# Merge gates as seven half products of quarters, token-major, with the merged tile transposed for the output projection

**Trace summary.** The page is one execution under the profiler, slowest core; times in us unless marked ns, Lnnn a source line. Parts: engine busy times, 40 slices in busy tenths (PEclk is TensorE's granted clock), DMA queues, the critical chain, the costliest instruction groups (busy, mean ns, idle before and its releaser), DMA issues.

```text
span 1585.7 us, 22660 instructions
## 1 busy us (share of the span) xinstructions
PE 1324.9 (84%) x9349; PEld 864.4 (55%) x9349; DVE 307.5 (19%) x715; ACT 211.4 (13%) x391; POOL 27.0 (2%) x90
## 2 busy tenths in 40 slices
PE   9999999897667487669999999998957747757797
PEld 4688887564334254335456888865533424433443
DVE  4222011610100010100632220115110010010026
ACT  2311000221111000001213120002111000000011
POOL 2000000000000000000100000000000000000000
PEclk9999999998878798879999999999988888888999
DMA  9633465589999999999774234736999999999990
GB/s 317 254 110 125 138 277 226 212 347 424 426 426 425 421 424 425 426 426 418 262 272 159 107 133 160 303 122 273 423 427 424 425 425 423 425 427 424 426 400 27
DMA packets 105229, 503.93 MB, mean 318 GB/s; under 512 B 15155, under 2 KB 18245, under 8 KB 55109
## 3 DMA queue, kind: packets, MB, share of 16 engines
q1 hardware_dynamic: 104564, 501.85, 78.1%
q10 hardware_dynamic: 592, 1.06, 0.2%
HBM read 501.83 MB, written 1.05 MB: 317 GB/s over the span
## 4 chain that ended last, share of the span: by engine, by line
PE 59%; DMA 34%; DVE 3%; issue 2%; ACT 1%; SPq 1%; ACTq 0%; POOLq 0%; DVEq 0%; POOL 0%
DMA ring<-in_w_down 34%; PE ps L661 17%; PE ps L1101 10%; PE ps L731 6%; PE ps L974 5%; PE ps L676 5%; PE ps L1066 4%; PE ps L1051 3%; PE ps L1113 2%; SPq L498 1%; DMA ring<-in_w_in 1%; PE ps L714 1%; PE ps L1196 0%; PE ps L703 0%; PE ps L808 0%
## 5 line engine op out<-in xcount | busy, mean ns | idle before, releaser
L1101 PE MATMUL ps<-ring,pads 128*32 128x512 f32 x896 | 165.4, 798 | 191.5 <-DMA ring<-in_w_down 191.4
L661 PE MATMUL ps<-xT,ring 128*128 128x256 f32 x1280 | 279.2, 379 | 0.0
L661 PEld LDWEIGHTS ps<-xT,ring 128*128 128x128 f32 x1280 | 242.7, 190 | 33.6 <-issue 1.0
L1066 PE MATMUL ps<-scratch,pads 128*32 128x256 f32 x2304 | 227.1, 379 | 3.3 <-ACT pads L1364 3.3
L1101 PEld LDWEIGHTS ps<-ring,pads 128*32 128x32 f32 x896 | 43.1, 141 | 291.5 <-issue 291.5
L1066 PE MATMUL ps<-ring,pads 128*32 128x256 f32 x1792 | 171.8, 379 | 0.0
L1066 PEld LDWEIGHTS ps<-scratch,pads 128*32 128x32 f32 x2304 | 128.2, 110 | 45.6 <-issue 7.3
L1051 PEld LDWEIGHTS ps<-pads,xT 128*128 128x128 f32 x1024 | 125.0, 200 | 27.0 <-issue 27.0
L1051 PE MATMUL ps<-pads,xT 128*128 128x128 f32 x1024 | 126.2, 284 | 10.4 <-issue 10.2
L1066 PEld LDWEIGHTS ps<-ring,pads 128*32 128x32 f32 x1792 | 98.3, 110 | 46.2 <-issue 10.0
L1113 PE MATMUL ps<-mats,pads 128*128 128x512 f32 x256 | 118.4, 605 | 3.5 <-ACT mats L1376 3.5
(11 more groups left out here) (253 smaller groups left out, 851.0 us busy)
## 6 DMA issues: line engine op xcount, KB each, us to landing
ring<-in_w_down SPq DMA_DIRECT2D x112, 1024.0 KB, 22.3
scratch<-in_w_gate SPq DMA_DIRECT2D x80, 1024.0 KB, 25.8
scratch<-in_w_up SPq DMA_DIRECT2D x64, 1024.0 KB, 26.3
ring<-in_w_up SPq DMA_DIRECT2D x64, 1024.0 KB, 26.0
ring<-in_w_in SPq DMA_DIRECT2D x48, 1024.0 KB, 7.2
ring<-in_w_gate SPq DMA_DIRECT2D x48, 1024.0 KB, 25.8
x<-in_w_down SPq DMA_DIRECT2D x16, 1024.0 KB, 26.0
ring<-in_w_br SPq DMA_DIRECT2D x12, 1024.0 KB, 5.0
```

The costliest lines, as they stand in the source:

```text
L661: ins = mm(out[:, m * SEQ:m * SEQ + SEQ], w[k // per][:, k % per, m * 128:m * 128 + 128], rhs[:, k, :], start=(k == 0), stop=(k == nk - 1))
L1066: ins = mm(ps[32 * j:32 * j + 32, 2, i * 256:i * 256 + 256], xgT[:, k, 32 * j:32 * j + 32], w[j][:, k, :], start=(k == 0), stop=(k == K - 1))
L1101: ins = mm(ps[32 * j:32 * j + 32, n, :], hT[:, cc, 32 * j:32 * j + 32], w[j][:, cc, n * 512:n * 512 + 512], start=(cc == 0), stop=(cc == 1))
```

**Old kernel.**

| What | Value |
|---|---|
| Time, median of 3 runs | 1585.63 us (1583.61 to 1588.01) |
| The profiled execution's own time | 1587.4 us |
| Its span | 1585.7 us |
| TensorE busy | 1324.9 us (84%) |
| VectorE busy | 307.5 us (19%) |
| ScalarE busy | 211.4 us (13%) |
| Mean granted TensorE clock | 0.926 of full |
| Memory read | 501.83 MB, 317 GB/s over the span |
| Chain that ended last | PE 59%, DMA 34%, DVE 3% |

**Task.**

```python
for i in range(DEPTH):
    h = x @ w_in[i]
    (a_b, a_c, a_x, gq, gk, gv, g_lr, g_r, c_q, c_kv, k_rope, gt_a, gt_b, gt_c) = jnp.split(h, split_pts, axis=-1)
    y_a = short_gated_conv(a_b, a_c, a_x, w_conv[i])
    ...
    wb = w_br[i]
    merged = (jax.nn.sigmoid(gt_a) * (y_a @ wb[:SC_WIDTH])
              + jax.nn.sigmoid(gt_b) * (y_b @ wb[SC_WIDTH:SC_WIDTH + GLA_VW])
              + jax.nn.sigmoid(gt_c) * (y_c @ wb[SC_WIDTH + GLA_VW:]))
    x = layer_norm(DN_ALPHA * x + merged @ w_o[i], ln1_g[i], ln1_b[i])
    y_m = hier_moe(x, w_grp[i], b_grp[i], w_exp[i], b_exp[i], w_gate[i], w_up[i], w_down[i])
    x = layer_norm(DN_ALPHA * x + y_m, ln2_g[i], ln2_b[i])
    ...
```

**Patch.** A gate's product is split into quarters of x (two token tiles by two halves of K) and of the weight (two halves of K by two halves of the output channels), and computed with seven products of quarters in place of eight. VectorE makes four sums of x quarters once per layer and four sums of weight quarters per branch. The products are token-major: 128 tokens are the stationary operand, 512 weight columns the moving one. VectorE adds the products in SBUF on their way to the sigmoid. The branch products and `merged` are token-major too, so `merged` is transposed on TensorE and copied into `xT`, from which the output projection reads. The loads of the gate units come in another order, and the early scratch slots of the expert stage are now released by the last gate product of the last branch (b), as the weight sums lie there. The changes to plain names, semaphores and the scratch of ScalarE's squares are left out below.

```diff
-    for _h in range(2):
-        JOBS += [f"gate_{_b}{_h}", f"br_{_b}{_h}"]
-        if (_b, _h) == ("a", 0):
-            JOBS += ["ybT"]
-JOBS += ["wo00", "wo01", "wo10", "wo11", "x1T0_lo", "x1T0_hi", "none", "logit0", "x1T1_lo", "x1T1_hi", "none", "none",
+    JOBS += [f"gate_{_b}P", f"gate_{_b}Q", f"br_{_b}0", f"br_{_b}1"]
+    if _b == "a":
+        JOBS += ["ybT"]
+JOBS += ["mT0_lo", "mT0_hi", "mT1_lo", "mT1_hi", "wo00", "wo01", "wo10", "wo11", "x1T0_lo", "x1T0_hi", "none", "logit0", "x1T1_lo", "x1T1_hi", "none", "none",
...
-    for _h in range(2):
-        UNITS += [f"gate_{_b}{_h}0", f"gate_{_b}{_h}1", f"wbr_{_b}{_h}"]
+    UNITS += [f"gate_{_b}00", f"gate_{_b}10", f"gate_{_b}11", f"gate_{_b}01", f"wbr_{_b}0", f"wbr_{_b}1"]
...
-        gate = [[EARLY + j for j in range(4)], [r[6], LATE, r[7], r[8]]]
-        up = [[EARLY + 4, EARLY + 5, r[0], r[1]], [r[9], r[10], SIG, MERGED]]
+        gate = [[EARLY + j for j in range(4)], [r[6], LATE, SIG, MERGED]]
+        up = [[EARLY + 4, EARLY + 5, r[0], r[1]], [r[7], r[8], r[9], r[10]]]
...
-        merged = v2(oM, K, SEQ)
-        sig = [v2(oM + 2048, 4, SEQ), v2(oM + 3072, 4, SEQ)]
+        merged = v2(oM, T, D)
+        sig = v2(oM + 2048, T, 2, 512)
...
+        xs = [v2(oE + 512 * i, 4, 128) for i in range(2)] + [v2(oKt + 512 * i, 4, 128) for i in range(2)]
+        ws = {b: [v2(o, SLOT) for o in ((oM, oM + 2048, oL) if b == "a" else (oAc, oKr, oL))] for b in BRANCHES}
...
-                    sp.wait_ge(sig_used, 4 * L + 4)
+                    sp.wait_ge(sig_used, 6 * L + 6)
                 elif slot == MERGED:
-                    sp.wait_ge(ring_free, 1 + L * PER_LAYER + unit_pos("wo_3") + 1)
+                    wait_full(sp, "mT1_hi", L)
                 elif slot >= RING:
-                    reader = unit_pos("wbr_b1" if slot == LATE else "gate_c11")
+                    reader = unit_pos("wbr_b1" if slot == LATE else f"gate_{BRANCHES[-1]}01")
...
+                def product(out, lhsT, rhs, more=False, signal=True):
+                    for k in range(4):
+                        ins = mm(out, lhsT[:, k, :], rhs[:, k, :], start=(k == 0 and not more), stop=(k == 3),
+                                 skip_group_check=True)
+                        if k == 0:
+                            flush(ins)
+                    if signal:
+                        ins.then_inc(product_full, 1)
+                    return ins
+                def gate(n, b):
+                    g = 3 * L + n
+                    x11, x12 = xT[:, 0:4, 0:128], xT[:, 4:8, 0:128]
+                    x22 = xT[:, 4:8, 128:256]
+                    w11, w21, w22 = (unit(f"gate_{b}{i}", L).rearrange("p (k n) -> p k n", k=4) for i in ("00", "01", "11"))
+                    t1, t2, t4 = (t_.rearrange("p (k n) -> p k n", k=4) for t_ in ws[b])
+                    t3 = unit(f"gate_{b}10", L).rearrange("p (k n) -> p k n", k=4)
+                    wait_unit(pe, f"gate_{b}00", L)
+                    start_job(f"gate_{b}P", L)
+                    product(half(f"gate_{b}P", 0), x11, w11)
+                    pe.wait_ge(xs_ready, 2 * L + 1)
+                    pe.wait_ge(ws_ready, 4 * g + 2)
+                    product(half(f"gate_{b}P", 1), xs[1], t2)
+                    start_job(f"gate_{b}Q", L)
+                    product(half(f"gate_{b}Q", 0), xs[0], t1)
+                    pe.wait_ge(xs_ready, 2 * L + 2)
+                    pe.wait_ge(ws_ready, 4 * g + 3)
+                    product(half(f"gate_{b}Q", 1), xs[2], t3)
+                    wait_unit(pe, f"gate_{b}01", L)
+                    pe.wait_ge(product_read, 3 * g + 1)
+                    end_job(f"gate_{b}P", product(half(f"gate_{b}P", 0), x12, w21, True, False))
+                    wait_unit(pe, f"gate_{b}11", L)
+                    pe.wait_ge(product_read, 3 * g + 2)
+                    product(half(f"gate_{b}Q", 0), xs[3], w22, True)
+                    pe.wait_ge(ws_ready, 4 * g + 4)
+                    pe.wait_ge(product_read, 3 * g + 3)
+                    end_job(f"gate_{b}Q", product(half(f"gate_{b}Q", 1), x22, t4, True, False))
+                    pe_release(4)
+                def branch(b, t, h):
+                    wait_unit(pe, f"wbr_{b}{h}", L)
+                    w = unit(f"wbr_{b}{h}", L).rearrange("p (k n) -> p k n", k=4)
+                    if h == 0:
+                        start_job(f"br_{b}{t}", L)
+                    for k in range(4):
+                        ins = mm(half(f"br_{b}{t}", h), yT[b][:, k, 128 * t:128 * t + 128], w[:, k, :],
+                                 start=(k == 0), stop=(k == 3))
+                        if k == 0:
+                            flush(ins)
+                    if h == 1:
+                        end_job(f"br_{b}{t}", ins)
+                def merged_transposes(t):
+                    pe.wait_ge(merged_ready, 2 * L + t + 1)
+                    for n, part in enumerate(("lo", "hi")):
+                        name = f"mT{t}_{part}"
                         start_job(name, L)
-                        w = unit(un, L).rearrange("p (k n) -> p k n", k=4)
-                        for m in range(4):
-                            for k in range(4):
-                                ins = mm(pair(name)[:, m * SEQ:m * SEQ + SEQ], w[:, k, m * 128:m * 128 + 128],
-                                         yT[b][:, k, :], start=(k == 0), stop=(k == 3))
-                                if m == 0 and k == 0:
-                                    flush(ins)
+                        for kk in range(4):
+                            k = 4 * n + kk
+                            ins = pe.transpose(half(name, 0)[:, kk * 128:kk * 128 + 128],
+                                               merged[:, t, k * 128:k * 128 + 128], ident[:, :])
+                            if kk == 0:
+                                flush(ins)
                         end_job(name, ins)
-                        pe_release(1)
-                        if h == 0 and b == "a":
-                            yb_transposes()
-                pe.wait_ge(sig_used, 4 * L + 3)
+                for n, b in enumerate(BRANCHES):
+                    gate(n, b)
+                    if b == "a":
+                        once(pe, "ya_ready", L)
+                    else:
+                        wait_read(pe, {"b": "ybT", "c": "yc"}[b], L)
+                    branch(b, 0, 0)
+                    branch(b, 0, 1)
+                    branch(b, 1, 0)
+                    if n == len(BRANCHES) - 1:
+                        merged_transposes(0)
+                    branch(b, 1, 1)
+                    pe_release(2)
+                    if b == "a":
+                        yb_transposes()
                 wo = [f"wo_{i}" for i in range(4)]
-                tm_quarter("wo00", wo, merged, L, 0, 0, lambda: pe.wait_ge(sig_used, 4 * L + 4))
-                tm_quarter("wo01", wo, merged, L, 0, 1)
-                tm_quarter("wo10", wo, merged, L, 1, 0)
-                tm_quarter("wo11", wo, merged, L, 1, 1, lambda: transposes_of_x("x1T", 1, L, 0))
+                wait_xT("mT", L, 0)
+                tm_quarter("wo00", wo, xT, L, 0, 0)
+                merged_transposes(1)
+                tm_quarter("wo01", wo, xT, L, 0, 1)
+                wait_xT("mT", L, 1)
+                tm_quarter("wo10", wo, xT, L, 1, 0)
+                tm_quarter("wo11", wo, xT, L, 1, 1, lambda: transposes_of_x("x1T", 1, L, 0))
...
+                for n, b in enumerate(BRANCHES):
+                    wait_full(act, f"gate_{b}P", L)
+                    if L + n:
+                        act.wait_ge(sig_used, 6 * L + 2 * n)
+                    done(f"gate_{b}P", act.activation(sig[:, 0, 0, :], half(f"gate_{b}P", 0), ACT.Sigmoid))
+                    for i, (t, h) in enumerate(((1, 1), (0, 1), (1, 0))):
+                        act.wait_ge(gate_summed, 3 * (3 * L + n) + i + 1)
+                        ins = act.activation(sig[:, t, h, :], sig[:, t, h, :], ACT.Sigmoid)
+                        if i > 0:
+                            ins.then_inc(sig_ready, 1)
+                    if b == "a":
+                        copy_out("ybT", L, ybT.rearrange("p a n -> p (a n)"), pair("ybT"))
                 act.mul(alpha_ident, ident[:, :], ALPHA).then_inc(ev["alpha_ready"], 1)
+                for t in range(T):
+                    copy_out(f"mT{t}_lo", L, xT[:, 0:4, 128 * t:128 * t + 128],
+                             half(f"mT{t}_lo", 0).rearrange("p (k n) -> p k n", k=4))
...
+                def x_sums(first):
+                    x11, x12 = xT[:, 0:4, 0:128], xT[:, 4:8, 0:128]
+                    x21, x22 = xT[:, 0:4, 128:256], xT[:, 4:8, 128:256]
+                    if first:
+                        link(dve.tensor_tensor(xs[0], x21, x22, ALU.add))
+                        ins = dve.tensor_tensor(xs[1], xs[0], x11, ALU.subtract)
+                    else:
+                        dve.tensor_tensor(xs[2], x11, x21, ALU.subtract)
```

(130 more changed lines are left out.)

**Predicted.** The prediction took TensorE, back to back at full granted clock, to bound the gates: 21.6 us less for six branches, 3.8 us added for transposes, net about 18 us, giving 1568.5 us, range 1565 to 1577 us.

**Outcome.** Faster: a run takes 1.2% less time than it did.

The changed kernel takes 1566.46 us (median of 4 runs, 1565.83 to 1566.96) against 1584.84 us for the kernel before, measured beside it: a ratio of 0.9881 with a 95% interval of 0.9868 to 0.9893, that is 17 to 21 us less. The medians differ by 18.4 us. The profiled executions differ by 20.8 us, 1564.9 against 1585.7 us of span: that of the kernel before took 1587.4 us, 2.6 us above the median, that of the changed kernel 1566.61 us.

What follows compares the result with a forecast made beforehand.

Steps and rivals of the forecast that it cites:

- The gain per gate: Gate stretch on TensorE: seven half products take 24.0 us against 27.6 us, 3.6 us less per branch, 21.6 us for six.
- Turning the operands alone is worth nothing: Gates on TensorE: eight token-major half products with 512 columns take 27.5 us, against 27.6 us for a whole gate before.
- The transposes: Merged tile on TensorE: four groups of eight at about 0.95 us add 3.8 us; copies hide behind last branch product and projection.
- VectorE's sums fit: Gate stretch: some 18 us more VectorE work per branch fits its idle time, with a microsecond or two of waits per layer.
- The later expert loads cost nothing: Early expert scratch slots come free about 25 us later per layer; loads still land in time; without slack, about 1618 us.
- The expert stage starts earlier by what the mixer saves: Expert stage, running at the memory's rate from its first release, just starts earlier by the mixer's saving, 9 us per layer.

**Why the prediction was right.**

The main cause is shown: TensorE ran without a break through the gates, and each gate now has seven half products of 3.43 us in place of eight. With eight plain products put back into the changed kernel, VectorE's sums left out and all else of it kept, the time went from 1566.5 to 1587.6 us, 21.2 us more, where six products of 3.43 us are 20.6 us.

- **The gain per gate.** Forecast was 3.6 us for each of six gates. The traces show 27.62 us before (twice 13.81) and 24.03 us after: 3.59 us. The forecast was 1568.5 us with a range of 1565 to 1577, and 1566.5 us were measured.
- **Turning the operands alone is worth nothing.** Right, but for 0.15 us per gate: eight token-major products of 512 columns take 27.47 us, against 27.62 us channel-major with 256. TensorE's weight loads fell by about half (busy 110.3 us in a gate stretch before, 56.4 us with eight token-major products), and the time of a gate hardly moved: they had been hidden behind the matmuls. The Trainium skill, "FP8 and Floating Point Precision", section "TensorE Precision Notes", counts four passes for a true float32 product; by an estimate from that, and on the assumption of one column per clock cycle, 512 columns are 4 x 512 / 2.4 GHz = 853 ns. The trace agrees, with 858 ns for one matmul of the program (two records, 0.429 us apart) at a granted clock of 1.00, the level of 2.4 GHz.
- **The transposes.** Forecast was 3.8 us in four groups; they took 0.87 us each, 3.5 us. Their copies were to hide behind the last branch product and the output projection, and no row of TensorE there has a wait. With eight products the changed form was 2.3 us slower than the kernel before (ratio 1.0011, 1.0001 to 1.0020), which is about their 3.5 us less what the token-major form gives back: 0.15 us per gate and 0.09 us per branch product (13.82 to 13.73 us), 1.4 us in all.
- **VectorE's sums fit.** Right, and with more room than forecast: I allowed one or two microseconds of waits per layer, and the trace shows none between the products of a gate. My 18 us of new work per branch were too high. Four sums at twice 1.22 us and six passes at half of it are 13.4 us by the prediction's own rows, and VectorE became 87.2 us busier, 14.5 us per branch, with the sums of x in it. With the weight sums doubled, 54.9 us more work on VectorE, the kernel took 1566.8 us, so the forecast did not hang on this. A sum of 2048 elements took 2.29 us; the Trainium skill, "VectorE: DVE Perf Modes", section "The perf-mode tier table (the rule you actually need)", has 2293 ns for a float32 `tensor_tensor` of that size, and the trace agrees.
- **The later expert loads cost nothing.** The early scratch slots came free 23.4 us later in layer 0 (217.07 to 240.44 us; forecast 25). With only a later release in the kernel before, by 41 us, the time was 1586.2 against 1585.4 us (ratio 1.0003, 0.9993 to 1.0012). This was the step that could have turned the result: with the release put back until after the output projection the kernel before took 1642.4 us (one run). In layer 0 that run had moved 11.6 MB less by 350 us, which is 27.2 us at 425 GB/s, and it reached the next layer's gates 26.8 us later.
- **The expert stage starts earlier by what the mixer saves.** Right, and this is how the gain lasts through a stage fed at 425 GB/s. That rate does not hold from the first release of a scratch slot (the kernel before moved 1 GB/s from 279 to 294 us and 4 GB/s from 318 to 322 us) but from the first load that the experts' own products release. That load is issued 3.9 us after the first expert product in both kernels and both layers, in layer 0 at 312.03 us where it was 322.80 us.

The centre was 2 us high. Its own terms do not add up to it: 1585.6 less 21.6 plus 3.8 us is 1567.8 us, and with one or two microseconds of waits in each of two layers 1569.8 to 1571.8 us; 1568.5 us has room for only 0.7 us of waits. Those waits did not come. Another 0.8 us is the kernel before, whose median came to 1584.8 us beside the changed kernel where it had been 1585.6, and 0.8 us is the net of TensorE's work, 18.6 us in place of 17.8, from shorter transposes and branch products.

Some microseconds outside the gates are not the change's own arithmetic: from the output projection to the first expert product, layer 0 got 0.4 us shorter and layer 1 2.0 us longer. Both hold 0.87 us for the second group of transposes. Most of the rest is the same 32 gather matmuls behind the router, which took 5.74 and 3.81 us in the two layers before and 4.71 and 4.94 us after. Their time goes with the granted clock, whose mean over them was 0.63 and 1.00 before and 0.81 and 0.78 after. In layer 0 of the kernel before the clock stood at 0.50 (1.2 GHz) from 310.0 to 312.3 us, behind waits of 1.2 and 1.0 us for the router; in layer 1 the same waits left it at 1.00. Why it falls in one layer and not in the other was not tried.

**What to carry to other kernels.**

Where an engine runs back to back at its full clock, as TensorE did here, arithmetic that is taken away comes back as its instruction time (21.2 us for six products of 3.43 us), and another engine that idles nine tenths of the stretch (VectorE was busy 11.9 of 125.2 us before) can pay for it; first check, row by row, that the operands of each product are ready before the product's turn. Count also what the extra scratch space holds back: here it delayed the loads of the next stage by 23 us, which was free only because the queue had an empty stretch ahead of that stage; 41 us were still free, and a delay of 77 us, until after the output projection, cost about 27 us per layer. A form that loads half as many stationary operands was worth only 0.15 us per gate, as those loads were already hidden.

**What the runs showed that was not expected.**

- The loads may be moved further than the change moves them at no price: with the release 41 us later in the kernel before, the core moved 424 GB/s in stretches of layer 0 (265 to 279 and 279 to 294 us) that had shown 171 and 1 GB/s, and the experts started no later (317.37 against 318.86 us).
- A late load was not paid in the time that it was late, but in the bytes that were missing once the slack was used up: 77 us of delay in layer 0 cost 27 us, the time of 11.6 MB at 425 GB/s.
- The 32 gather matmuls behind the router took 5.74 us in one layer and 3.81 us in the other of the same program, the kernel before, at granted clocks of 0.63 and 1.00. This swing of almost 2 us is a tenth of the gain; whether the change has a part in it stays open.
